# Prompt attention in a decoder layer: exponentials transposed unweighted, the weights applied behind the value products

**Profile.** One profiled execution on the slowest core, in us unless ns is written; L12 is line 12 of the kernel. 1 busy time (PEld: TensorE's weight loads), 2 busy tenths in 40 slices (PEclk: granted clock), 3 DMA queues, 4 the chain that ended last, 5 costly groups with the idle time before them and its releaser, 6 DMA issues.

```text
span 1260.1 us, 25031 instructions
## 1 busy us (share of the span) xinstructions
PE 1220.3 (97%) x9304; PEld 1090.7 (87%) x9304; DVE 800.9 (64%) x1460; ACT 572.1 (45%) x1015; POOL 192.7 (15%) x379
## 2 busy tenths in 40 slices
PE   5999999999999999999999998999999999999997
PEld 3899999999999998998556667999999999978775
DVE  2787778742323366242578866588988888733466
ACT  3365555532211135252466655146555666523443
POOL 3000000000000036642292061031000000041000
PEclk9999999999999999999989999989999999999999
DMA  9835555556332235768352064623333323394564
GB/s 295 278 105 183 163 176 170 172 174 207 127 119 77 85 100 123 168 167 250 85 126 60 2 202 119 214 93 98 101 101 92 97 87 92 108 290 128 160 188 127
DMA packets 222195, 179.88 MB, mean 143 GB/s; under 512 B 48136, under 2 KB 199480, under 8 KB 222025
## 3 DMA queue, kind: packets, MB, share of 16 engines
q1 hardware_dynamic: 215201, 160.28, 43.5%
q0 software_dynamic: 6896, 18.35, 4.9%
HBM read 169.47 MB, written 13.35 MB: 145 GB/s over the span
## 4 chain that ended last, share of the span: by engine, by line
PE 88%; DVE 5%; ACT 3%; DMA 2%; issue 1%; DVEq 1%; SPq 0%; POOL 0%; ACTq 0%; POOLq 0%
PE ps L1500 30%; PE ps L367 26%; PE ps L1101 9%; PE ps L326 3%; PE ps L2990 2%; PE ps L2165 2%; PE ps L1656 2%; PE ps L2182 1%; PE ps L2978 1%; DMA RAW<-in_w_ffn_out_dram 1%; PE ps L309 1%; PE ps L2155 1%; PE ps L2274 1%; PE ps L1708 1%; PE ps L447 1%
## 5 line engine op out<-in xcount | busy, mean ns | idle before, releaser
L1500 PE MATMUL ps<-UH,WH 128*128 128x288 f32 x512 | 152.2, 297 | 0.9 <-DVE RS L1588 0.9
L1500 PE MATMUL ps<-UH,WL 128*128 128x288 f32 x512 | 150.9, 295 | 0.0
L1500 PE MATMUL ps<-UL,WH 128*128 128x288 f32 x512 | 150.7, 294 | 0.0
L1500 PE MATMUL ps<-TB,WH 128*128 128x288 f32 x736 | 148.7, 294 | 0.0
L286 DVE TENSOR_TENSOR WL<-RAW,WH 128x1024 fp32r<-128x1024 f32 x61 | 75.7, 1243 | 113.5 <-ACT WH L282 111.4
L282 ACT ACTIVATE WH<-RAW 128x1024 fp32r<-128x1024 f32 x61 | 64.3, 1055 | 142.0 <-PE ps L367 128.7
L1500 PEld LDWEIGHTS ps<-TB,WH 128*128 128x128 f32 x736 | 118.1, 188 | 0.0
L1448 DVE TENSOR_TENSOR WL<-RAW,WH 128x512 fp32r<-128x512 f32 x144 | 98.9, 687 | 28.7 <-ACT WH L1443 28.7
L1500 PE MATMUL ps<-TB,WL 128*128 128x288 f32 x368 | 108.7, 295 | 0.0
L367 PE MATMUL ps<-UH,WH 128*128 128x288 f32 x480 | 103.7, 297 | 1.6 <-DVE WL L286 1.6
L1443 ACT ACTIVATE WH<-RAW 128x512 fp32r<-128x512 f32 x144 | 90.3, 627 | 28.7 <-PE ps L1500 23.5
(11 more groups left out here) (458 smaller groups left out, 2724.8 us busy)
## 6 DMA issues: line engine op xcount, KB each, us to landing
AW<-in_w_ada_dram SPq DMA_DIRECT2D x42, 512.0 KB, 4.5
RAW<-in_w_ffn_in_dram SPq DMA_DIRECT2D x72, 256.0 KB, 2.9
RAW<-in_w_ffn_out_dram SPq DMA_DIRECT2D x36, 512.0 KB, 3.9
RAW<-in_w_ffn_in_dram SPq DMA_DIRECT2D x34, 512.0 KB, 3.9
AR<-in_w_ffn_in_dram SPq DMA_DIRECT2D x18, 512.0 KB, 3.8
AR<-in_w_ada_dram SPq DMA_DIRECT2D x7, 1024.0 KB, 11.4
RAW<-in_w_ffn_out_dram SPq DMA_DIRECT2D x16, 448.0 KB, 3.7
AR<-in_w_ada_dram SPq DMA_DIRECT2D x14, 512.0 KB, 6.2
```

The costliest lines, as they stand in the source:

```text
L1500: mm = nc.tensor.matmul(acc(bank), W[g % 4][:, k * P:(k + 1) * P], R[:, k, :], start=(k == 0 and z == 0 and i in (0, 1, 3)), stop=(k == HK ...
```

**Timings so far.**

| what | value |
|---|---|
| time, median of 3 runs | 1263.01 us (1262.76 to 1264.58) |
| span of the profiled execution (its own record) | 1260.1 us |
| TensorE busy (PE) | 1220.3 us, 97% of the span |
| VectorE busy (DVE) | 800.9 us, 64% |
| ScalarE busy (ACT) | 572.1 us, 45% |
| the chain that ended last, by engine | PE 88%, DVE 5%, ACT 3%, DMA 2% |

**Task.**

```python
        o_c = jnp.einsum('bgrqc,bgcd->bgrqd', p_c.astype(vc.dtype), vc)
        ...
        p_s = masked_softmax(s_s, (d_s >= 0)[:, :, None])
        o_s = jnp.einsum('bgrqk,bgqkd->bgrqd', p_s.astype(vs.dtype), vs)
        ...
        p_w = masked_softmax(s_w, mask_w)
        o_w = jnp.einsum('bgrqk,bkgd->bgrqd', p_w.astype(vw.dtype), vw)
        g = gt.reshape(B, qb, 3, N_KV, REP).transpose(2, 0, 3, 4, 1)[..., None]
        o = g[0] * o_c + g[1] * o_s + g[2] * o_w
```

**Modification.** The exponentials are transposed as they are, without weights. The weights (gate over sum) of a step are made in a small tile, `weights`. `values` puts the products of a branch into a bank of its own (6 or 7), beside them the weights, spread over the 64 rows of each group by a product with the identity, and for br 0 the compressed part. ScalarE copies all that to SBUF (`rows_out`), once per step and branch, and VectorE multiplies and adds (`combine`) into QT. The samples' compressed attention moves to the second half of bank 7, in halves where it was wider.

```diff
             def turn(u, br):
...
-                    pe.wait_ge(pn_ready, 4 * u + 2 * br + g + 1)
+                    pe.wait_ge(p_ready, 4 * u + 2 * br + g + 1)
...
             def values(u, br):
                 r, t = step(u)
                 pt_wait(pe, u, br)
-                out, c = ps[:, 6, t * P:(t + 1) * P], (MVS, MVW)[br] - MKC
-                if br == 0:
-                    if u % 4 == 0 and r >= 1:
-                        pe.wait_ge(o_a, r)
-                    for g in range(NG):
-                        nc.tensor.matmul(out[64 * g:64 * g + 64], VCP[32 * t:32 * t + 32, g * DH:(g + 1) * DH],
-                                         PTC[32 * t:32 * t + 32, REP * g + r, :], start=True, stop=False,
-                                         tile_position=(32 * t, 64 * g))
+                if u:
+                    pe.wait_ge(o_read, 2 * (u - 1) + br + 1)
+                if br and u in CMP_READ:
+                    pe.wait_ge(cmp_v, CMP_READ[u])
+                c = (MVS, MVW)[br] - MKC
                 for k in range(t + 1):
                     for g in range(NG):
-                        mm = nc.tensor.matmul(out[64 * g:64 * g + 64], NAT[:, k, c * P + g * DH:c * P + (g + 1) * DH],
-                                              PT[br][:, g, k * P:(k + 1) * P], start=False, stop=(br == 1 and k == t))
+                        mm = nc.tensor.matmul(ps[64 * g:64 * g + 64, 6 + br, 0:P], NAT[:, k, c * P + g * DH:c * P + (g + 1) * DH],
+                                              PT[br][:, g, k * P:(k + 1) * P], start=(k == 0), stop=(k == t))
                 mm.then_inc(av_done, 1)
+                if br:
+                    sample_cmp_pe(pe, u + 1)
+                else:
+                    pe.wait_ge(w_ready, u + 1)
+                k0 = xslot(u, 2 * br)
+                for g in range(NG):
+                    mm = nc.tensor.matmul(ps[64 * g:64 * g + 64, 6 + br, P:2 * P], WGT[:, k0 + g:k0 + g + 1].to_broadcast([P, DH]),
+                                          IDN[:, :], start=True, stop=True)
+                if br == 0:
+                    for g in range(NG):
+                        mm = nc.tensor.matmul(ps[64 * g:64 * g + 64, 6, 2 * P:3 * P], VCP[32 * t:32 * t + 32, g * DH:(g + 1) * DH],
+                                              PTC[32 * t:32 * t + 32, REP * g + r, :], start=True, stop=True,
+                                              tile_position=(32 * t, 64 * g))
+                mm.then_inc(o_ready, 1)
...
+            def rows_out(u, br):
+                act.wait_ge(o_ready, 2 * u + br + 1)
+                if u:
+                    act.wait_ge(comb, 2 * (u - 1) + br + 1)
+                nc.scalar.activation(OW3[br], ps[:, 6 + br, 0:(3 - br) * P], ACT.Copy).then_inc(o_read, 1)
...
             for u in range(NU + 1):
                 if u:
                     pt_evac(act, u - 1, 0)
-                if u % 4 == 1 and u > 1:
-                    o_evac(act, u // 4 - 1)
                 if 0 < u < NU:
                     exps(u, 0, 3)
                 if u:
                     pt_evac(act, u - 1, 1)
+                sample_cmp_act(act, u - 1)
+                if u > 1:
+                    rows_out(u - 2, 1)
                 if 0 < u < NU:
                     exps(u, 3, 4)
+                if u:
+                    rows_out(u - 1, 0)
...
-            o_evac(act, REP - 1)
+            rows_out(NU - 1, 1)
...
-            def weighted(u, br):
+            def weights(u):
                 r, t = step(u)
-                k0 = xslot(u, 2 * br)
-                dve.wait_ge(p_ready, 4 * u + 2 * br + 2)
-                nc.vector.reciprocal(WGT[:, k0:k0 + 2], SUM[:, k0:k0 + 2])
+                k0 = xslot(u, 0)
+                w = WGT[:, k0:k0 + 4]
+                dve.wait_ge(p_ready, 4 * u + 4)
+                nc.vector.reciprocal(w, SUM[:, k0:k0 + 4])
                 nc.vector.drain()
-                for g in range(NG):
-                    x = X[k0 + g][:, 0:(t + 1) * P]
-                    nc.vector.tensor_scalar(x, x, WGT[:, k0 + g:k0 + g + 1], GN[:, 1 + br, r + REP * g, t:t + 1],
-                                            ALU.mult, ALU.mult).then_inc(pn_ready, 1)
+                w = w.rearrange("p (b g) -> p b g", b=2)
+                nc.vector.tensor_tensor(w, w, GN[:, 1:3, r:r + REP + 1:REP, t], ALU.mult).then_inc(w_ready, 1)
+
+            def combine(u, br):
+                r, t = step(u)
+                o, w, oc = OW3[br][:, 0:P], OW3[br][:, P:2 * P], OW3[0][:, 2 * P:3 * P]
+                half = FX[:, (5 + u % 2) * P:(6 + u % 2) * P]
+                dve.wait_ge(o_read, 2 * u + br + 1)
+                if br == 0:
+                    nc.vector.tensor_tensor(o, o, w, ALU.mult)
+                    nc.vector.drain()
+                    nc.vector.tensor_tensor(half, oc, o, ALU.add).then_inc(comb, 1)
+                else:
+                    nc.vector.tensor_tensor(o, o, w, ALU.mult)
+                    nc.vector.drain()
+                    nc.vector.tensor_tensor(QT[:, 4 + r, t * P:(t + 1) * P], half, o, ALU.add).then_inc(comb, 1)
 
             for u in range(NU + 1):
-                for br in range(2):
-                    if u:
-                        weighted(u - 1, br)
-                    if u < NU:
-                        for g in range(NG):
-                            biased(u, 2 * br + g)
+                if u < NU:
+                    biased(u, 0)
+                    biased(u, 1)
+                if u:
+                    weights(u - 1)
+                if u > 1:
+                    combine(u - 2, 0)
+                if u < NU:
+                    biased(u, 2)
+                    biased(u, 3)
                 if u:
                     pt_evac(dve, u - 1, 1)
                 sample_cmp_dve(dve, u - 1)
+                if u > 1:
+                    combine(u - 2, 1)
+            combine(NU - 1, 0)
+            combine(NU - 1, 1)
...
             elif ring_bank(f) == 6:
-                pe.wait_ge(o_a, REP)
+                pe.wait_ge(comb, 2 * NU)
```

More of the change, by code:

```diff
@@ L157, in build @@
         STT = sb("STT", [TT, 9 * NT])
+        over_x = ExitStack()
+        FX = sb("FX", [P, HK * HT], F32, over_x)
+        over_x.close()
         FACX = sb("FACX", [P, HK * HT], F32R)
@@ L224, in build @@
         x_t = sem("x_t")
-        ada_ready = sem("ada_ready")
         bt_ready = sem("bt_ready")
@@ L1986, in attn_pool @@
             D_ = PX[:, 1240:1424].rearrange("p (b t) -> p b t", b=NB)
-            pool.wait_ge(exs_ready, 1)
+            pool.wait_ge(turned_a, EXS_READY)
             pool.drain()
@@ L2109, in attn_pe @@
             conv_pe(pe, 0, 0, 4)
-            pe.wait_ge(gn_ready, 1)
+            pe.wait_ge(turned_a, GN_READY)
             for b in range(NB):
@@ L2118, in attn_pe @@
                     mm.then_inc(spn_t, 1)
-            pe.wait_ge(exs_ready, 1)
+            pe.wait_ge(turned_a, EXS_READY)
             conv_pe(pe, 1, 0, 2)
@@ L2209, in attn_pe @@
                     scores(u + 1, 1)
-                sample_cmp_pe(pe, u - 1)
             values(NU - 1, 1)
@@ L2267, in sample_values @@
                 else:
-                    pe.wait_ge(cmp_a, 3)
+                    pe.wait_ge(cmp_a, 5)
                     pe.wait_ge(vnw_in, 32)
@@ L2360, in attn_act @@
             nc.scalar.activation(GN.rearrange("p c h t -> p (c h) t"),
-                                 ps[:, 0, 0:P].rearrange("p (t n) -> p n t", t=4)[:, 0:24, :], ACT.Copy).then_inc(gn_ready, 1)
+                                 ps[:, 0, 0:P].rearrange("p (t n) -> p n t", t=4)[:, 0:24, :], ACT.Copy).then_inc(turned_a, 1)
             compress_evac(act, 1, 0, 0, 3)
@@ L2364, in attn_act @@
             act.wait_ge(spn_t, 1)
-            nc.scalar.activation(EXS.rearrange("p g b t -> p (g b t)"), ps[:, 5, 0:480], ACT.Copy).then_inc(exs_ready, 1)
+            nc.scalar.activation(EXS.rearrange("p g b t -> p (g b t)"), ps[:, 5, 0:480], ACT.Copy).then_inc(turned_a, 1)
             compress_evac(act, 1, 0, 3, NB)
@@ L2403, in attn_act @@
                     nc.scalar.activation(WBI[:, :], AWF[:, 1032:1032 + WIN + NI][:, ::-1], ACT.Copy).then_inc(rev_done, 1)
-                sample_cmp_act(act, u - 1)
-            o_evac(act, REP - 1)
+            rows_out(NU - 1, 1)
             def exp_slc(p):
@@ L2458, in attn_act @@
                 nc.scalar.activation(UH[:, m, :], QT[:, m, :], ACT.Copy).then_inc(uh_done, 1)
+            act.wait_ge(comb, 2 * NU)
             for m in range(4, KT):
@@ L2697, in build @@
         BV = MU[:, 560:562]
+        OW3 = [FX[:, 0:3 * P], FX[:, 3 * P:5 * P]]
+        CMP_COPY, CMP_READ = (5, 6, 11, 12), {2: 1, 8: 3, 10: 4}
         GD = nc.dram_tensor("gate_dram", [3, NB, NH, NI], F32, kind="Internal").ap()
@@ L2721, in build @@
         rev_done = sem("rev_done")
-        gn_t, gn_ready = sem("gn_t"), sem("gn_ready")
-        spn_in, spn_t, exs_ready = sem("spn_in"), sem("spn_t"), sem("exs_ready")
+        gn_t, turned_a = sem("gn_t"), sem("turned_a")
```

(48 more changed lines are left out.)

**Estimate beforehand.** The prediction took TensorE to set the pace, with VectorE nearly as full: 11.8 us for the pairs, less 5 for relief, plus 1 at the end, is +7.8 us, taken as +7: 1270 us, range 1261 to 1277.

**Effect.** The kernel now needs 0.54% more time.

The kernel after the change takes 1269.66 us (median of 4 runs, 1267.12 to 1272.59), the kernel before 1263.08 us in the same comparison. The ratio is 1.0054 with a 95% interval of 1.0037 to 1.0071: slower by 6.6 us, about half a percent.

A forecast was written before the change was run, and what follows sets the result against it.

The forecast's parts named there:

- TensorE sets the pace: Two middle stretches where the change acts: TensorE busy 18.37 and 19.08 of 20 us, VectorE 18.06 and 16.51.
- The pairs at 0.37 us each: TensorE, weights spread over 64 rows: 32 pairs at 0.37 us, issue gap included, add 11.8 us.
- The relief of VectorE gives 5 us: Four groups of heads: without VectorE's multiplications most idle TensorE time fills, about 5 us back, 2.3 us of waits among it.
- The wait for ScalarE's copies: TensorE's 3.3 us wait in the whole stage for ScalarE's copy of the transposed block was to stay.
- ScalarE's copies fit: ScalarE, two more copies per step: should fit, as it waited 26.6 us for transposes; a late copy can delay transposition.
- VectorE ends with less work: VectorE gets small products and sums but loses the multiplications of exponentials by weights, so has less work than before.
- the end costs 1 us: Stage end: the next stage waits for a last copy and combination, about 1 us more, an estimate.
- The strongest other side: VectorE really paces scores, exponentials and weights; relief closes group gaps, pairs cost half: about 1258 us; faster by over 0.2%: 0.18.

**Why the prediction was right in its total and wrong in its terms.**

The main cause is the added work on TensorE. The change makes 32 pairs of products that spread the weights over 64 rows, on the engine that sets the pace of this stage. With all but the first two pairs left out, the kernel takes 1262.53 us instead of 1269.66, and 0.9989 of the time before (0.9977 to 1.0002). So these 30 pairs cost 7.1 us by the medians, 0.24 us each, as much as the whole loss of 6.6 us; all else nearly cancels (5.2 us given back, 4.9 us lost elsewhere, see below). Made twice, the pairs lengthen the four heads by another 6.08 us in the trace, and the median by 3.9 us.

The forecast was 1270 us, made of +11.8 us for the pairs, -5 us for the relief and +1 us at the end, with a little taken off the pairs for missing gaps. Point by point:

- "TensorE sets the pace": held. In the last three of the four heads, at full clock in both traces, it is busy 59.48 of 60.55 us after the change, against 52.60 of 56.24 before. Of 6.88 us more work, 2.57 us went into its idle time and 4.31 us show in the length.
- The pairs at 0.37 us each, 11.8 us in all: this is the term that was mis-sized most. The row it was taken from, the pair for the compressed part, includes a gap between groups whose weights differ in shape. Of the new pairs, 26 stand behind products of their own shape, and those of them that lie on the chain of work that ended last take 0.22 us each; the other six, behind products and transpositions of the samples' attention that run between, take 0.37 us. By the run without them, 30 pairs cost 7.1 us. The forecast had seen that some would follow without a gap, but took off less than 1 us for it.
- The relief of VectorE gives 5 us: right in size. The kernel before with the multiplications left out and the transpositions waiting for the exponentials alone took 1257.67 us, 5.2 us less than the 1262.88 us of its comparison (0.9946 to 0.9974). The mechanism, that this fills most of TensorE's idle time, is shown only in part: in the last three heads 1.96 us came back and 2.23 of 3.64 us stayed idle. Where the rest came back stays open, since the first head of the kernel before ran partly at the lower clock (0.85 over the head). The wait for ScalarE's copies, which was to stay, was halved by the whole change in these heads (2.2 to 1.1 us).
- ScalarE's copies fit, VectorE ends with less work, and the end costs 1 us: as a term this was too small. From 1257.67 us (relief alone) to 1262.53 us (relief with copies, combination and handover, and two pairs) are 4.9 us. The copies did fit in the last three heads, which take 54.28 and 54.40 us in these two runs. The handover to the samples' attention is 1.30 us of the 4.9 in the traces, near the 1 us forecast: the third fill of the samples' ring (the banks that their transposed keys go through) waits for the last combination, and VectorE reaches its next copy later. The kernel after shows it at the end of the stage:

```profile
727.52 0.29 DVE L2575 TENSOR_TENSOR FX<-FX 128x128 f32<-128x128 f32 x1 [0.49 <-ACT FX L2396]
727.89 0.29 DVE L2577 TENSOR_TENSOR FX<-FX 128x128 f32<-128x128 f32 x1
728.10 0.28 DVE L2579 TENSOR_TENSOR FX<-FX 128x128 f32<-128x128 f32 x1
...
728.46 0.29 DVE L2581 TENSOR_TENSOR AR<-FX 128x128 f32<-128x128 f32 x1
...
728.80 1.09 PE L2232 MATMUL ps<-IDN,AR 128*128 128x128 f32 x8 [0.24 <-DVE AR L2581]
728.87 1.08 DVE L2602 TENSOR_TENSOR AR<-AR,MU 128x896 f32<-128x896 f32 x1
...
729.87 1.28 DVE L2854 COPY AR<-ps 128x512 f32<-128x512 f32 x2
730.61 0.66 PE L2232 MATMUL ps<-IDN,AR 128*128 128x128 f32 x4 [0.71 <-DVE AR L2854]
```

  Four small combinations stand in a row (727.52 to 728.75), and the transpositions (L2232) then wait 0.24 us for the last of them and 0.71 us for a copy that comes late behind it. Another 1.57 us lie in the first head: 0.44 us are the two pairs that were kept (0.22 us each on the chain), and the rest is mainly waits for VectorE (0.4 us before one group of products, 0.8 us within the scores). The kernel after, with all its pairs, does not have these waits, and the five pairs left out of its first head saved only 0.20 us there; so how much is charged to the pairs and how much to the rest depends on the order in which they are taken away. Some 1.9 us of the 4.9 are not placed: they lie outside the stretches compared. Part of them may be TensorE's clock, which was low for a stretch behind the stage in the profiled execution without pairs (0.91 over 760 to 780 us; one group of 52 products took 4.82 us there and 3.21 us in the kernel with relief alone); this was not tried apart.

The measured terms, with the two kept pairs counted as pairs, are -5.2 us for the relief, +4.5 for copies, combination and handover, and +7.5 for the pairs: +6.8 us, against -5 + 1 + 11.8 = +7.8 us as forecast. They are differences from one run to the next, so that they add up to the measured total is no proof of the single terms. That the forecast total came out was luck: a term too large by about 4.3 us met a term too small by about 3.5 us.

The strongest other side said that the pairs cost half and VectorE's relief closes the gaps between groups too, giving 1258 us. Half of 11.8 us is 5.9 us, so it needed about 11 us back, a figure for which it gave no row. The pairs were indeed cheaper (0.24 instead of 0.37 us), but the relief gave 5.2 us.

**What to carry to other kernels.**

Moving a scaling from in front of a product to behind it takes it off the chain of waits, but if the scale then has to be spread by the engine that sets the pace, the spreading can cost more than the relief gives: here 7.1 us against 5.2 us, with TensorE busy 98% of the last three heads. When work is priced by a neighbouring row, ask whether that row includes a gap that the new work won't have: here the shape of the weights loaded before it made 0.22 or 0.37 us of the same pair. And count the end of a stage as its own term, since a result that passes through two more engines there delays what waits for its bank.

**What the runs showed that was not expected.**

The gap of about 0.15 us before a group on TensorE (0.37 less 0.22 us) goes with some changes in the shape of the loaded weights, not with a new group as such. Pairs behind value products of the same shape (128*64) take 0.22 us on the chain, pairs behind a transposition of 128*63 0.37 us. Between transpositions of 128*63 and of 128*128, in the kernel without most pairs, there is no gap, so a pair put between these two adds two gaps: 0.52 us.

Some stretches at the lower clock lie in different places in each profiled execution: within the first head before the change (4 us at 0.50), behind the stage after it (0.63 over 4 us), with the same mean of 0.987 over the span. A comparison of one head across two traces can then even have the wrong sign: the first head took 23.38 us before and 20.91 us after the change, although the change adds work to it.
